# Moving gathered dot products, splits, loads and next-layer fetches inside a two-layer decoder trunk

**Trace summary.** One profiled execution on the slowest core, in us unless ns is written; L12 is line 12 of the kernel. 1 busy time (PEld: TensorE's weight loads), 2 busy tenths in 40 slices (PEclk: granted clock), 3 DMA queues, 4 the chain that ended last, 5 costly groups with the idle time before them and its releaser, 6 DMA issues.

```text
span 4343.0 us, 52668 instructions
## 1 busy us (share of the span) xinstructions
PE 3936.1 (91%) x20314; PEld 3425.3 (79%) x20314; DVE 2689.2 (62%) x4394; ACT 1813.0 (42%) x2737; POOL 2023.7 (47%) x1038
## 2 busy tenths in 40 slices
PE   7899768898989998999978997688999899899997
PEld 5578557698989997888856886566999899788886
DVE  3624684248886637887646247822588766388876
ACT  4542443232337753333344424432323577433332
POOL 3333223347775544554233323243588755454551
PEclk9999889999989999999989998899999999999999
DMA  2110101237778879999621101012488788799994
GB/s 100 64 59 11 39 10 68 93 127 270 267 254 290 308 269 364 348 359 361 223 97 63 59 16 39 15 70 95 136 290 285 254 294 308 288 370 351 352 363 153
DMA packets 270792, 844.70 MB, mean 194 GB/s; under 512 B 24880, under 2 KB 90576, under 8 KB 268112
## 3 DMA queue, kind: packets, MB, share of 16 engines
q1 hardware_dynamic: 196816, 572.87, 37.1%
q0 software_dynamic: 73728, 268.47, 17.0%
HBM read 736.39 MB, written 104.86 MB: 194 GB/s over the span
## 4 chain that ended last, share of the span: by engine, by line
PE 65%; DVE 20%; DMA 6%; ACT 4%; POOL 3%; issue 1%; SPq 1%; DVEq 0%; ACTq 0%; POOLq 0%
PE ps L823 24%; PE ps L763 15%; PE ps L491 8%; DVE mid L1244 5%; PE ps L736 4%; PE ps L803 3%; DMA ring<-in_wstream 3%; DVE back L1244 3%; DVE mid L1250 2%; DVE mid L1333 2%; POOL ring_r L1703 1%; PE ps L632 1%; DMA resid<-in_uexp,back 1%; ACT mid L888 1%; ACT back L888 1%
## 5 line engine op out<-in xcount | busy, mean ns | idle before, releaser
L763 PE MATMUL ps<-ring_r 128*128 128x384 f32 (+1 forms) x3712 | 1016.8, 349 | 73.3 <-POOL ring_r L1703 69.7
L763 PEld LDWEIGHTS ps<-ring_r 128*128 128x128 f32 x3712 | 692.6, 192 | 98.6 <-issue 55.3
L1703 POOL TENSOR_TENSOR ring_r<-ring,ring_r 128x1024 fp32r<-128x1024 f32 x232 | 574.6, 2478 | 396.2 <-ACT ring_r L1151 394.5
L823 PE MATMUL ps<-mid_r,back_r 128*128 128x512 f32 x2880 | 663.8, 391 | 23.0 <-DVE back_r L1503 23.0
L823 PEld LDWEIGHTS ps<-mid_r,back_r 128*128 128x128 f32 x2880 | 544.2, 189 | 137.2 <-issue 23.6
L763 PE MATMUL ps<-mid_r,ring_r 128*128 128x384 f32 (+1 forms) x1856 | 642.7, 346 | 0.0
L1675 POOL TENSOR_TENSOR ring_r<-ring,ring_r 128x1024 fp32r<-128x1024 f32 x94 | 250.6, 2669 | 547.1 <-ACT ring_r L898 528.9
L1717 POOL DMA_INDIRECT resid<-in_vexp,back x128 | 255.6, 1997 | 386.5 <-DVE back L1508 384.4
L823 PE MATMUL ps<-ring_r,back_r 128*128 128x512 f32 x1728 | 396.9, 389 | 0.0
L1162 ACT ACTIVATE back<-ps 128x384 f32<-128x384 f32 x256 | 125.8, 491 | 605.3 <-PE ps L763 600.0
L823 PEld LDWEIGHTS ps<-ring_r,back_r 128*128 128x128 f32 x1728 | 324.3, 188 | 67.4
(11 more groups left out here) (243 smaller groups left out, 7142.3 us busy)
## 6 DMA issues: line engine op xcount, KB each, us to landing
ring<-in_wstream SPq DMA_DIRECT2D x326, 512.0 KB, 4.2
mid<-in_vexp SPq DMA_DIRECT2D x160, 512.0 KB, 14.0
back<-in_wstream SPq DMA_DIRECT2D x98, 512.0 KB, 3.6
keys_dram<-back SPq DMA_DIRECT2D x256, 192.0 KB, 5.2
ring<-in_vexp SPq DMA_DIRECT2D x96, 512.0 KB, 8.8
gates_dram<-mid SPq DMA_DIRECT2D x6, 4096.0 KB, 16.6
gates_dram<-back SPq DMA_DIRECT2D x6, 4096.0 KB, 16.1
mid<-keys_dram SPq DMA_DIRECT2D x16, 1536.0 KB, 19.1
```

The costliest lines, as they stand in the source:

```text
L763: ins = pe.matmul(ps[:, n % 2, 0:T - lo_col], w, x_, start=k == 0 and i == 0, stop=k == KC - 1 and i == 2)
L823: ins = pe.matmul(ps[:, 2 + 2 * q + h, :], w, hf(page + h), start=b == 0 and i == 0, stop=b == NK - 1 and i == 2)
L1703: pool.tensor_tensor(hf(u_raw(n), 2), pg(u_raw(n), 2), hf(u_high(n), 2).bitcast(F32), ALU.subtract).then_inc(u_lo, 1)
```

**Timings so far.**

| what | value |
|---|---|
| time, median of 3 | 4328.72 us |
| time of the profiled execution | 4344.88 us |
| span of its profile | 4343.0 us |
| TensorE busy | 3936.1 us (91%) |
| VectorE busy | 2689.2 us (62%) |
| GpSimd busy | 2023.7 us (47%) |
| chain that ended last | TensorE 65%, VectorE 20%, DMA 6% |
| one dot product of a gathered row (L1375), mean | 1216 ns, x206 in the trace |
| VectorE waits at the start of the two router tiles of 940 to 1300 us (L1404, for the scores' copy by ScalarE) | 22.8 us, 2 times |
| 16 chunk scans between the two linear groups of layer 0 (L1362) | 7.30 us |
| TensorE's sum of squares at the start (L458) | from 10.66 us, for 9.09 us |
| first reciprocal of the norm at the start (L1254) | at 26.63 us |
| value blocks of layer 0 | from 1640.54 us |

**Computes.**

```python
def peer_ffn(h, w_q, sub_keys, u, v):
    ...
        q = (xb @ w_q).astype(F32).reshape(n, PEER_HEADS, 2, PEER_QDIM // 2)
        scores = jnp.einsum("nhpd,hpkd->nhpk", q, sub_keys.astype(F32))
        top_s, top_i = lax.top_k(scores, PEER_TOPK)
        ...
        best_s, best_pos = lax.top_k(cand_s, PEER_TOPK)
        experts = jnp.take_along_axis(cand_i, best_pos, axis=-1)
        gates = jax.nn.softmax(best_s, axis=-1)
        u_sel = u[experts]
        v_sel = v[experts]
        act = jax.nn.gelu(jnp.einsum("nd,nhkd->nhk", xb, u_sel).astype(F32))
        coeff = (gates * act).astype(xb.dtype)
        return jnp.einsum("nhk,nhkd->nd", coeff, v_sel)
...
    for l in range(DEPTH):
        h = rmsnorm(x, norm_mix[l])
        x = x + hybrid_mixer(h, ...)
        h = rmsnorm(x, norm_ffn[l])
        x = x + peer_ffn(h, peer_w_q[l], peer_sub_keys[l], peer_u[l], peer_v[l])
    return rmsnorm(x, norm_final)
```

**Modification.** Six dots fewer are taken in each of three router tiles, and as many more in the outer-product units. GpSimd splits a key block before it issues gathers, and begins the gathers one block later. SyncE issues the first keys load four units earlier with one value block, and the first gates load after the last key block's load, ahead of two value blocks. During the value blocks it fetches the next layer's parameters and first two ring blocks; at the start these follow the constants, and x comes in two halves. ScalarE does a one-element square root ahead of each norm, and its parameter work later; VectorE does part of its parameter work after the norm. The chunk scans of the last linear group follow the state updates of the one before, one head each.

```diff
--- before.py
+++ after.py
@@ -80,7 +80,7 @@
 NQB = 16
 NB = NQB + NK
 TILE_KEYS = (12, 20, 20, 20)
-TILE_DOTS = (0, 24, 24, 24)
+TILE_DOTS = (0, 18, 18, 18)
 UNIT = 8
 N_UNIT = TD // UNIT
 N_CAND = 4 * TK + 12 * 4
@@ -337,25 +337,36 @@
         @block.sync
         def _(sp):
             t = Tally(sp)
-            sp.dma_start(pg(XT, KC), x).then_inc(x_loaded, 16)
+            sp.dma_start(pg(XT, 4), x[:, 0:4 * T]).then_inc(x_loaded, 16)
+            sp.dma_start(pg(XT + 4, 4), x[:, 4 * T:8 * T]).then_inc(x_stored, 16)
             sp.dma_start(cf[:, :], const_f).then_inc(c_loaded, 16)
             sp.dma_start(cm[:, :], const_m).then_inc(c_loaded, 16)
+
+            def load_params(l):
+
+                sp.dma_start(pc[:, :], pcol[l]).then_inc(p_loaded, 16)
+                sp.dma_start(wg[64:80, :], wgate[l]).then_inc(p_loaded, 16)
+
+            def load_ring(l, n):
+
+                sp.dma_start(pg(ring_raw(n), 2), wstream[l * N_STREAM + n]).then_inc(ring_loaded[RING_ORDER[n]], 16)
+
+            load_params(0)
+            load_ring(0, 0)
+            load_ring(0, 1)
             for l in range(L):
                 if l:
                     sp.wait_ge(acc_done, l * KC)
-                sp.dma_start(pc[:, :], pcol[l]).then_inc(p_loaded, 16)
-                sp.dma_start(wg[64:80, :], wgate[l]).then_inc(p_loaded, 16)
-                if l:
                     sp.dma_start(x_dram, pg(XT, KC)).then_inc(x_stored, 16)
                 base = l * N_STREAM
-                for n in range(N_RING):
+                for n in range(2, N_RING):
                     if ring_before(n) >= 0:
                         sp.wait_ge(block_done, l * N_RING + ring_before(n) + 1)
                     elif n >= 52:
                         sp.wait_ge(osum_done, 4 * l + 3)
                     elif n >= 40:
                         sp.wait_ge(osum_done, 4 * l + 2)
-                    sp.dma_start(pg(ring_raw(n), 2), wstream[base + n]).then_inc(ring_loaded[RING_ORDER[n]], 16)
+                    load_ring(l, n)
                     if n == 2:
                         sp.dma_start(pg(SMALL, 4)[:, 0:1792], small[l]).then_inc(small_loaded, 16)
                     if n == N_IN + 1:
@@ -415,14 +426,15 @@
                     unit = n - NQB - sum(TILE_KEYS)
                     if 0 <= unit < N_UNIT and unit % (NG // UNIT) == NG // UNIT - 1:
                         store_gates(unit // (NG // UNIT))
-                    if unit == N_UNIT - 1:
+                    if unit == N_UNIT - 4:
                         sp.wait_ge(gate_stored[0], 16 * (N_GRAN // 2) * (l + 1))
                         load_keys(0)
-                        for b in range(3):
-                            load_values(b)
-                    if n == NB - 3:
+                        load_values(2)
+                    if n == NB - U_SLOTS - 1:
                         sp.wait_ge(gate_stored[1], 16 * (N_GRAN // 2) * (l + 1))
                         load_gates(0)
+                        load_values(0)
+                        load_values(1)
 
                 for b in range(3, 5):
                     sp.wait_ge(key_done, (l + 1) * NB - 6 + b)
@@ -432,11 +444,17 @@
                     load_values(b)
                 load_gates(1)
                 load_keys(1)
+                if l + 1 < L:
+                    load_params(l + 1)
                 for b in range(8, NK):
                     load_values(b)
                     if b >= V_SLOTS and b % VG == VG - 1 and b // VG + 1 < NK // VG:
                         load_gates(b // VG + 1)
                         load_keys(b // VG + 1)
+                if l + 1 < L:
+                    sp.wait_ge(mix_done, (l + 1) * NK - 3)
+                    load_ring(l + 1, 0)
+                    load_ring(l + 1, 1)
             sp.wait_ge(h_ready, (2 * L + 1) * KC)
             sp.dma_start(out, pg(HT, KC)).then_inc(out_stored, 16)
             sp.wait_ge(out_stored, 16)
@@ -906,9 +924,12 @@
                 blk[0] += n
 
             def norm(l, first, scale=1.0 / D):
+                f(cols[:, 19:20], eps_c, ACT.Sqrt)
                 if first and l == 0:
                     act.wait_ge(x_loaded, 16)
                 for k in range(KC):
+                    if first and l == 0 and k == 4:
+                        act.wait_ge(x_stored, 16)
                     if not first:
                         t.take(x_ready)
                     elif l:
@@ -991,16 +1012,16 @@
             t.take(ones_ready)
             for l in range(L):
                 norm(l, True)
-                params(l)
                 ahead(l, 1)
                 if l:
-                    act.wait_ge(x_stored, 16 * l)
+                    act.wait_ge(x_stored, 16 * (l + 1))
                 for k in range(KC):
                     act.wait_ge(h_ready, 2 * l * KC + k + 1)
                     f(hf(X_HI + k), pg(HT + k), ACT.Copy, h_hi)
                 ahead(l, 2)
                 act.wait_ge(small_loaded, 16 * (l + 1))
                 f(small_rows(SMALL_HI), pg(SMALL, 2)[:, 0:768], ACT.Copy, small_hi)
+                params(l)
 
                 c_in = pg3(C_IN, 4, T + 3)
                 evacs(l, 4, lambda m, src: f(c_in[:, m, 3:T + 3], src, ACT.Copy, evac_done))
@@ -1225,6 +1246,8 @@
 
                 for b in range(1, NK):
                     split_values(b)
+                if l + 1 < L:
+                    ahead(l + 1, 1)
                 act.wait_ge(mix_done, (l + 1) * NK)
                 for q in range(NTILE - 1):
                     f(pg(Y_TOK + 2 * q, 2), ps[:, 2 + 2 * q:4 + 2 * q, :], ACT.Copy, y_evac)
@@ -1271,6 +1294,8 @@
                 tt(lbt[:, 0:4], lb[0], lbt[:, 8:12], sub)
                 tt(lbt[:, 4:8], lb[1], lbt[:, 8:12], sub, par_dve)
 
+            def more_params(l):
+
                 t.take(par_act)
                 ts(lamc, par("lam", 0, 4), -1.0, 0.0, mul, ALU.max)
                 tt(lamc, lamc, tmpc, add)
@@ -1308,7 +1333,7 @@
                 for h in range(NH):
                     stt(S[:, h, :], S[:, h, :], col(h, c), ps[:, 5, h * C:(h + 1) * C], mul, add, s_ready if h == NH - 1 else None)
 
-            def linear(q, k, qs2, between=None, beside=None):
+            def linear(q, k, qs2, between=None, beside=None, behind=None):
 
                 tt_mask = ident.unsqueeze(1).broadcast_to([P, NC, C])
                 v(dve.memset(pg(L_S), 0.0), la_ready)
@@ -1353,8 +1378,11 @@
                         beside(n)
                 t.take(la_k)
                 v(dve.memset(pg(L_S), 0.0), s_ready)
+                v(dve.tensor_copy(glc.rearrange("p (h c) -> p h c", h=NH), pg3(L_B, NH)[:, :, C - 1::C]))
                 for c in range(NC):
-                    state_update(pg3(L_S, NH, C), lambda h, c: pg3(L_B, NH)[:, h, (c + 1) * C - 1:(c + 1) * C], c)
+                    state_update(pg3(L_S, NH, C), lambda h, c: glc[:, h * NC + c:h * NC + c + 1], c)
+                    if behind:
+                        behind(c)
 
             def scan_chunks(dst, src, data0):
                 for c in range(NC):
@@ -1526,6 +1554,7 @@
                 params(l)
                 norm("norm_mix")
                 split_h(X_HI, HT)
+                more_params(l)
 
                 for m in range(4):
                     dve.wait_ge(evac_done, j0 + m + 1)
@@ -1630,9 +1659,7 @@
                     stt(pg(D_F, 2), pg(D_F, 2), 0.0, pg(L_QS, 2), ALU.max, add)
                     ts(pg(D_F, 2), pg(D_F, 2), -1.0 / 16, None, mul)
 
-                linear(B_Q, LB_K, L_QS2, between=d_decay)
-                for h in range(NH):
-                    scan_chunks(pg(L_B + h), pg(D_F + h // 2), ones[:, :])
+                linear(B_Q, LB_K, L_QS2, between=d_decay, behind=lambda h: scan_chunks(pg(L_B + h), pg(D_F + h // 2), ones[:, :]))
                 linear(D_Q, D_K, D_QS2, between=lambda: norm_rows(B_ROOT), beside=lambda h: norm_head(h, L_O, 4, "hgrn_norm"))
                 norm_rows()
                 norm_heads(L_O, 12, "gla_norm")
@@ -1718,12 +1745,12 @@
 
                 p = 0
                 for n in range(NB):
-                    if n == NQB + TILE_KEYS[0] + 2:
+                    split_block(n)
+                    if n == NQB + TILE_KEYS[0] + 3:
                         t.take(idx_ready)
-                    while n >= NQB + TILE_KEYS[0] + 2 and p < min(P, dots_due(n) + 3):
+                    while n >= NQB + TILE_KEYS[0] + 3 and p < min(P, dots_due(n) + 3):
                         fetch_keys(p)
                         p += 1
-                    split_block(n)
                 pool.wait_ge(dot_done, (l + 1) * P)
                 for p in range(P):
                     if p == 5:
```

**Outcome.** Run time went down by 1.8%.

The changed kernel takes 4252.46 us (median of 4 runs, 4249.2 to 4264.42) against 4329.61 us for the kernel before (median of 4, 4327.03 to 4332.07): 77 us less, a ratio of 0.9824 with a 95% interval of 0.9807 to 0.984.

The account below looks back on a forecast made before the run. TensorE was taken to bound the kernel where it runs without holes (outer-product units, value blocks); gains of 40, 30, 12, 8 and 11 us sum to 101, less 4 for DMA contention: 4232 us, range 4200 to 4275.

Parts of the forecast that it names:

- Router tiles: Router tiles: earlier splits and 6 dots fewer per tile remove most of TensorE's wait for GpSimd's splits; 20 us per layer, 40 us.
- The new wait for the last tile's indices: Router tiles: a new wait for the last tile's indices eats some of the gain there; no size of its own.
- Outer-product units: Outer-product units: the 18 dots' 22 us are hidden; their 9 MB raise DMA traffic by about a tenth, from share 0.87.
- The slower way that the prediction named: Units become DMA-bound, 27 us per layer; tail gains nothing, router tiles little; about 4345 us; slower by over 0.2% given 0.04.
- Tail: Tail: TensorE's idle 7.4 us before a late key block and 12 us for gates shrinks; 15 us per layer, 30 us.
- Value blocks: Early value blocks: DMA contention takes 4 us off the gain.
- Boundary between the layers: Between the layers: the norm's reciprocal starts near 2182.5 instead of 2195.06, without waits for ring block and parameters; 12 us.
- Start: Kernel start: a split x and late parameters bring the norm's reciprocal from 26.63 to about 18; 8 us.
- Scans: Chunk scans: hidden in recurrence waits except the last head's; 5.5 us of 7.3 per layer, 11 us.

**Why the prediction was right, and where it missed.**

The forecast was 4232 us, 97 us less, with a range of 4200 to 4275; the measured 4252 us, 77 us less, lies in it. The main cause of the gain is that TensorE, which bounds this kernel, stopped waiting in two places of each layer. With the moved dots and the splits in front of the gathers both put back, the router tiles took 595 us in all instead of 535, and the kernel 4272 us; with the old order of the tail loads alone put back, the tail took 117 us instead of 75, and the kernel 4279 us. The main reason that it was not more is that gathers were moved to where 4 MB stores of gates go out: with those stores halved and spaced three units apart, the kernel took 4206 us. The 34 us gained at the start, at the layer boundary and in the scans were read from the two traces alone; no run put them back.

- Router tiles: TensorE's waits for GpSimd's splits would mostly go, 40 us over both layers. Right in mechanism, undersized: 57 us. The three tiles of layer 0 took 97 to 106 us each and now two of them 87.3 us, which is TensorE's own time for 20 blocks and the scores. TensorE's idle time in the tiles fell by 39.5 us, almost the forecast 40, but not as it was worked out: the step took 20 us out of "29.6 us per layer", and 29.6 us is layer 0's wait alone, while layer 1's was 16.8 us. What it left out is that TensorE's own work got 17.5 us shorter, with the granted clock at 0.98 to 1.00 of full speed instead of 0.94 to 0.98 beside the waits. The new wait for the last tile's indices that it allowed for did not come (4.6 us against 4.7). Most of the gain comes with the fewer dots: with them alone the tiles took 541 us, with the order of the splits alone 558, with both 535, with neither 595.
- Outer-product units: 18 more dots would be hidden, since VectorE had room and the DMA engines' share was 0.87. This is the step that failed. The units grew by 15 us per layer, 30 us in all. VectorE did have room. But a mean share over 50 us does not show a 4 MB store: in the 23 us after one the engines were 0.96 busy at 382 GB/s, and a key block's load behind it took 17.9 us. The stage's median is 8 us, and behind a store such a load already took 13.6 to 15.3 us in the kernel before. This kernel can bear some 13.1 us, a little over two units of 5.95 us, from a load's issue to its landing; what went beyond that became a stop of TensorE, with the delay of the next unit 5.8 to 7.6 us. So the margin was used up before the change, with stops of 0.5 to 2.2 us that the mean share hid. The slower way that the prediction named, units bound by DMA at 27 us each, had the right place and the wrong measure: no bandwidth limit of the whole stage was reached, since the kernel with halved stores moved 325 GB/s there without a stop. The order of splits and gathers shares in it. It was not in the forecast that splits in front of gathers cost anything; with 18 dots they lengthen the units by 10 us in all and shorten the tiles by 6, so this part of the change is worth nothing measurable: with the order alone put back the kernel took 4249 us.
- Why the order lengthens the units is argued and not shown: GpSimd waits for a dot and issues the next gather at once in the old order; in the new one a freed buffer waits until a split is done, so gathers leave in groups.
- Tail: 30 us; measured 44 us. The mechanism was right: in layer 0 TensorE waited 7.7 us for a late key block and 11.9 us for the gates, and both waits are gone. The step took 15 us per layer where the two waits alone add up to 19.6 us, and the clock that had fallen beside them (0.85 over the tail) came back to 1.00, which made TensorE's own work there 3 us shorter (40.9 to 38.0 us).
- Value blocks: 4 us given back for both layers; measured 10 us. TensorE starts them 21 to 23 us sooner after the tail's loads, and the DMA engines are full from the first one on (a share of 1.04 as the profile counts it, 401 GB/s, over the first 56 us). SyncE's issues then stand for some 16 us in each layer (5.19 and 9.75 us at the two parameter loads in layer 0, 16.16 us in three value loads in layer 1, which has no parameters to fetch), the ninth value block is asked for only then and lands 11.1 us later, and TensorE waits 5.7 us in layer 0 and 4.9 us in layer 1. With the old order of the tail loads the stage took 527 and 529 us instead of 533 and 534: in layer 0 the ninth block was then asked for 16 us behind the stage's first matmul instead of 24, and TensorE waited for no value block in either layer, though issues took 9.6 us at the same places.
- Boundary between the layers: the norm's reciprocal would start 12 us sooner once the ring block and the parameters are no longer waited for; measured 12.1 us, from 26.2 to 14.0 us behind the first transpose.
- Start: 8 us; measured 5.6. The halves of x did not matter: TensorE's first matmul went only from 10.66 to 9.68 us, since it also waits for the constants, whose load ended at 9.6 us behind x. The rest lies between the end of the sum of squares and the norm's reciprocal, where the parameter work stood: 6.9 us before (19.75 to 26.63), 1.7 us now (19.3 to 21.06).
- Scans: 11 us; measured 16 us between group B's state updates and the output projection, 7.4 to 8.8 us per layer. The 7.3 us of scans went; that other kernels with the same code took 5 to 9 us less than before shows how loose this number is.

In the sum the misses went both ways: tiles, tail and scans brought 36 us more than forecast, the units and value blocks took 36 us more, and the start gave 2 us less. That these cancelled is luck. They leave the forecast of 97 us within 4 us of the 93 us between the two profiled executions; the other 16 of the 20 us missed are that the one of before, from which the terms came, ran 15 us above its median.

The Trainium skill, DMA: Bandwidth & Descriptors, section "Issuing engines are not separate DMA queues", says that transfers started by the scalar, sync and gpsimd engines run on the same 16 DMA engines and interleave. The traces agree: gathers issued by GpSimd moved the landing of key blocks issued by SyncE (median of the units stage 8.2 us in the changed kernel, 5.5 us with 18 gathers fewer there and all else the same). Its section "Queues, rings and completion order" says that each DMA engine consumes the descriptors of one issuer in ring order. That fits the load that was issued 5 us behind a 4 MB store of the same issuer and landed after 17.9 us; a load issued from another engine was not tried.

**What to carry to other kernels.**

Before moving transfers into a stage because its DMA share leaves room, look at the largest transfer in it: how long does the most urgent load issued just behind it take to land, and how long can its reader wait? If that margin is thin, cut the large transfer in pieces and space them; here that was worth 46 us, more than half of what the whole change brought (77 us). When an engine does both the feeding of the bottleneck and requests that wait for buffers, give it fewer of those requests where buffers free slowly before reordering them: here the dots alone brought 53 of 59 us in the tiles, the order alone 36, and the order on top of the dots next to nothing.

**What the runs showed of the hardware that was not expected.**

- A key block of 512 KB landed in 5.2 to 5.5 us (median) with 1.2 gathers per unit beside it and in 8.2 us with 1.5 per unit. Where one issued 5 us behind a 4 MB store held TensorE up, it had taken 13.6 to 15.3 us in the kernel before and 14.1 to 18.6 us in the changed one; with the moved gathers alone put back it took up to 19.5 us at a median of 5.5 us. With the store in two halves the median was 8.9 us, a higher one, and only one unit was late, by 0.6 us: what counts is the worst landing against the 13.1 us that this kernel can bear, not the median.
- Issuing a transfer from SyncE, 0.33 us as a rule, took 8.82 us for a value block right behind a 4 MB store and a 1.5 MB load (10.14 us in the kernel before), and 9.75 us for a parameter load of 16 KB at the start of the value blocks. The loads behind it waited for that too: behind the 8.82 us, a key block's load then took 12.01 us itself.
- In the first 56 us of the value blocks the DMA engines moved 401 GB/s at a share of 1.04, as the profile counts it; over the rest of them (330 GB/s at 0.90) they are not the limit, and TensorE is.
